# A hybrid attention and mixture-of-experts step: seven places for down matrices, and the second norm's rows spread by one-hot products

### Which function is being tuned?

```python
def hier_moe(h, rg_w, rg_b, re_w, re_b, w_gate, w_up, w_down):
    ...                       # each token picks one group of four, then two experts of eight in it
    y = jnp.zeros_like(t)
    for g in range(N_GROUPS):
        hid = jax.nn.silu(jnp.einsum('td,edf->tef', t, w_gate[g])) * jnp.einsum('td,edf->tef', t, w_up[g])
        y = y + jnp.einsum('tef,efd->td', hid * combine[:, g, :, None], w_down[g])
    return y.reshape(B, L, D)

def trunk_layer(x, c, gla_s0, k_cache, v_cache, slopes, p):
    sh1, sc1, gt1, sh2, sc2, gt2 = adaln(c, ada_w, ada_b)
    ...                       # projection, two kinds of attention, output projection
    x = layer_norm(DEEPNORM_ALPHA * x + gt1 * mix, ln1_g, ln1_b)
    h2 = x * (1 + sc2) + sh2
    x = layer_norm(DEEPNORM_ALPHA * x + gt2 * hier_moe(h2, rg_w, rg_b, re_w, re_b, w_gate, w_up, w_down), ln2_g, ln2_b)
```

### What was edited?

There are seven places in turn for the down matrices, and still five for gate and up. The sixth is `biasH`, free after the attention scores; the seventh, `down_w`, lies over `skT`, `gaT`, `svt` and a part of `skt`, free after the last product of the router. Expert 5's down matrix is now the first expert load in the queue, expert 6's comes behind expert 4's three, and the others keep their order. The second norm's scale and shift are loaded as 16 rows of 128 into `crow`. In the passes e = 12, 14, 16 and 18 of the expert loop TensorE spreads four of these rows each over all partitions, by products with a one-hot column, and ScalarE copies them into `modrt`. The block weights `wsl`, which stood in `modrt`, have a tile of their own.

```diff
     R = 5
+    RD = R + 2
+    LN2_AT = (12, 14, 16, 18)
...
-        ln2 = biasH[:, :, :].rearrange("p h n -> p (h n)").rearrange("p (a n) -> p a n", a=2)
+        with nc.sbuf_tensor("down_w", [P, KD * UC], f32) as down_w:
+            pass
...
+        ln2 = modrt[:, :].rearrange("p (a n) -> p a n", a=2)
...
-        wsl = modrt[:, 2 * D - 2 * NBLK:2 * D].rearrange("p (a b) -> p a b", a=2)
+        wsl = sb("wsl", [P, 2, NBLK])
...
+        def down_place(k):
+            return piece(k, 2) if k < R else biasH[:, :, :].rearrange("p h n -> p (h n)") if k == R else down_w[:, :]
...
-        ORDER = FIRST + [(e, r) for e in range(3, E) for r in range(3)]
+        ORDER = [(R, 2)] + FIRST + [(e, r) for e in (3, 4) for r in range(3)] + [(R + 1, 2)]
+        ORDER += [(e, r) for e in range(5, E) for r in range(3) if (e, r) not in ORDER]
...
             for e, r in ORDER:
-                k, n = e % R, e // R
-                if e < 2:
+                k, n = (e % R, e // R) if r < 2 else (e % RD, e // RD)
+                if e == R and r == 2:
+                    sp.wait_ge(s_ev, 4 * NT)
+                elif e == R + 1 and r == 2:
+                    sp.wait_ge(pe_wtb, 1)
+                elif e < 2:
...
-                        sp.wait_ge(pe_dn[k], b // R)
-                        load(e, k, 2)
+                        sp.wait_ge(pe_dn[b % RD], b // RD)
+                        load(e, b % RD, 2)
...
-            pool.wait_ge(s_ev, 4 * NT)
-            pool.dma_start(ln2[:, 0, :], ln2_g.to_broadcast([P, D])).then_inc(s_ln2, 16)
-            pool.dma_start(ln2[:, 1, :], ln2_b.to_broadcast([P, D])).then_inc(s_ln2, 16)
+            pool.dma_start(crow[0:KD, :], ln2_g[0, :].rearrange("(k p) -> k p", p=P)).then_inc(s_ln2, 16)
+            pool.dma_start(crow[KD:2 * KD, :], ln2_b[0, :].rearrange("(k p) -> k p", p=P)).then_inc(s_ln2, 16)
...
+                if e in LN2_AT:
+                    q = LN2_AT.index(e)
+                    act.wait_ge(ln2_ready, q + 1)
+                    act.activation(modrt[:, 512 * q:512 * (q + 1)], bank[7][:, :], ACT.Copy).then_inc(ln2_ev, 1)
...
+                if e in LN2_AT:
+
+                    q = LN2_AT.index(e)
+                    pe.wait_ge(s_ln2, 32)
+                    pe.wait_ge(ov_ready, 1)
+                    for c in range(4):
+                        mm = pe.matmul(bank[7][:, c * P:(c + 1) * P], ident[0:2 * KD, 4 * q + c:4 * q + c + 1].to_broadcast([2 * KD, P]),
+                                       crow[:, :], start=True, stop=True)
+                    mm.then_inc(ln2_ready, 1)
```

More of the change, by code:

```diff
@@ L270, in hymba_stream_step @@
         w_gu = [sem(f"gate_up_loaded{k}") for k in range(R)]
-        w_dn = [sem(f"down_loaded{k}") for k in range(R)]
+        w_dn = [sem(f"down_loaded{k}") for k in range(RD)]
         pe_gu = [sem(f"gate_up_done{k}") for k in range(R)]
-        pe_dn = [sem(f"down_done{k}") for k in range(R)]
+        pe_dn = [sem(f"down_done{k}") for k in range(RD)]
+        ln2_ready, ln2_ev = sem("ln2_products"), sem("ln2_broadcast")
         s_fin = [sem(f"final_rows{j}") for j in range(NT)]
@@ L437, in load @@
             def load(e, k, r):
-                dst = piece(k, r).rearrange("p (h k n) -> p h k n", h=2, k=4) if r < 2 else piece(k, r).rearrange("p (f n) -> p f n", f=NF)
+                dst = piece(k, r).rearrange("p (h k n) -> p h k n", h=2, k=4) if r < 2 else down_place(k).rearrange("p (f n) -> p f n", f=NF)
                 sp.dma_start(dst, expert_src(e, r)).then_inc(w_gu[k] if r < 2 else w_dn[k], 16)
@@ L643, in _ @@
                 pool.wait_ge(s_g[a], 16 * (E // 2) + 16)
-            pool.wait_ge(s_ln2, 32)
+            pool.wait_ge(ln2_ev, 4)
             for q, j in enumerate(FINAL[:-1]):
@@ L1335, in turn_h, with down @@
                 pe.transpose(bank[4][:, 0:P], hid[:, a, :], ident[:, :]).then_inc(pe_hT, 1)
-            def down(a, k, loaded, turned, free):
-                pe.wait_ge(w_dn[k], loaded)
+            def down(b, turned, free):
+                a, k = b % 2, b % RD
+                pe.wait_ge(w_dn[k], 16 * (b // RD + 1))
                 pe.wait_ge(hT_ev, turned)
@@ L1341, in down @@
                     pe.wait_ge(y_ev2, free)
-                w = piece(k, 2).rearrange("p (f n) -> p f n", f=NF)
+                w = down_place(k).rearrange("p (f n) -> p f n", f=NF)
                 for f in range(NF):
@@ L1360, in _ @@
                     b = e - 1
-                    down(b % 2, b % R, 16 * (b // R + 1), b + 1, b - 1 if b >= 2 else None)
+                    down(b, b + 1, b - 1 if b >= 2 else None)
+                if e in LN2_AT:
[6 more added lines that the diff above has]
+                    mm.then_inc(ln2_ready, 1)
             pe.wait_ge(ov_ready, 1)
@@ L1375, in _ @@
                             turn_x(b % 2, 16 * ((b + 2) // 2 + 1), b + 1)
-                        down(b % 2, b % R, 16 * (b // R + 1), b + 1, b - 1)
+                        down(b, b + 1, b - 1)
                     pe.wait_ge(xe_ev, min(E + 2 * i + 4, NBLK))
@@ L1857, in gated_rows @@
                 a = b % 2
-                dve.wait_ge(pe_dn[b % R], b // R + 1)
+                dve.wait_ge(pe_dn[b % RD], b // RD + 1)
                 if free is not None:
@@ L1896, in _ @@
                         gated_rows(b, 16 * (b // 2))
-            dve.wait_ge(s_ln2, 32)
+            dve.wait_ge(ln2_ev, 4)
             def spread(q):
```

### What did one profiled run look like?

One profiled execution on the slowest core, in us unless ns is written; L12 is line 12 of the kernel. 1 busy time (PEld: TensorE's weight loads), 2 busy tenths in 40 slices (PEclk: granted clock), 3 DMA queues, 4 the chain that ended last, 5 costly groups with the idle time before them and its releaser, 6 DMA issues.

```text
span 706.0 us, 10964 instructions
## 1 busy us (share of the span) xinstructions
PE 583.8 (83%) x4542; PEld 367.1 (52%) x4542; DVE 333.0 (47%) x600; ACT 143.6 (20%) x371; POOL 113.4 (16%) x151
## 2 busy tenths in 40 slices
PE   3779999899897588999855999988888878779891
PEld 2459999676774365445544655544444434435320
DVE  2473442464643564397588254443333343343455
ACT  1441441254333135011111100000000000000132
POOL 4000000100001022100022123322222222121313
PEclk9779999999999689999955899999999999999986
DMA  8991311001204989910299899999999999999172
GB/s 303 370 262 61 70 60 60 16 1 43 77 1 157 390 297 316 328 51 40 97 398 332 333 405 412 410 407 408 409 412 411 411 411 408 412 409 407 70 270 119
DMA packets 71289, 180.99 MB, mean 256 GB/s; under 512 B 21564, under 2 KB 25508, under 8 KB 66628
## 3 DMA queue, kind: packets, MB, share of 16 engines
q1 hardware_dynamic: 60612, 163.39, 61.7%
q0 software_dynamic: 7936, 14.09, 5.7%
q10 hardware_dynamic: 2688, 2.77, 1.1%
HBM read 176.25 MB, written 14.45 MB: 270 GB/s over the span
## 4 chain that ended last, share of the span: by engine, by line
PE 43%; SPq 28%; DVE 11%; DMA 9%; ACT 4%; issue 3%; ACTq 0%; DVEq 0%; POOLq 0%
SPq L439 27%; PE bank L977 8%; PE bank L1223 8%; PE bank L1044 6%; PE bank L1327 5%; DMA ring<-in_ada_w_dram 3%; DMA ring<-in_moe_w_up_dram 3%; PE bank L931 2%; PE bank L1345 2%; PE bank L1026 2%; DMA x_tok<-in_x_sample_dram 2%; PE bank L1068 1%; PE bank L1085 1%; DVE x_tok L1916 1%; PE bank L1386 1%
## 5 line engine op out<-in xcount | busy, mean ns | idle before, releaser
L1327 PE MATMUL bank<-late_w,xT 128*64 128x256 f32 x672 | 88.0, 418 | 22.8 <-DMA late_w<-in_moe_w_up_dram 19.9
L1327 PEld LDWEIGHTS bank<-late_w,xT 128*64 128x64 f32 x672 | 52.5, 145 | 64.5 <-DMA late_w<-in_moe_w_up_dram 30.5
L1848 DVE COPY xT<-bank 128x512 f32<-128x512 f32 x38 | 26.2, 692 | 120.5 <-PE bank L1313 119.9
L1327 PE MATMUL bank<-ring,xT 128*64 128x256 f32 x480 | 59.6, 401 | 13.8 <-DMA ring<-in_moe_w_up_dram 11.8
L866 ACT ACTIVATE sgl<-bank 128x128 f32<-128x128 f32 x36 | 10.0, 277 | 241.9 <-PE bank L1327 241.9
L1327 PEld LDWEIGHTS bank<-ring,xT 128*64 128x64 f32 x480 | 35.0, 139 | 42.4 <-DMA ring<-in_moe_w_up_dram 20.3
L618 POOL DMA_INDIRECT expert_rows<-ye,dsti x36 | 36.5, 1015 | 124.0 <-DVE ye L1867 124.0
L611 POOL DMA_INDIRECT xg<-h_scratch,srci x38 | 38.9, 1023 | 98.8 <-PE bank L1313 88.5
L1864 DVE SCALAR_TENSOR_TENSOR S<-bank,modrt,S 128x512 f32<-128x512 f32 x36 | 27.0, 750 | 32.6 <-PE bank L1345 32.3
L1345 PE MATMUL bank<-late_w,hT 128*64 128x512 f32 x168 | 40.7, 604 | 0.0
L1044 PE MATMUL bank<-ring_r,h_high 128*128 128x512 f32 (+1 forms) x140 | 38.2, 414 | 0.0
(11 more groups left out here) (330 smaller groups left out, 859.5 us busy)
## 6 DMA issues: line engine op xcount, KB each, us to landing
ring<-in_ada_w_dram SPq DMA_DIRECT2D x22, 1024.0 KB, 11.4
late_w<-in_moe_w_gate_dram SPq DMA_DIRECT2D x21, 1024.0 KB, 20.1
late_w<-in_moe_w_up_dram SPq DMA_DIRECT2D x21, 1024.0 KB, 22.0
late_w<-in_moe_w_down_dram SPq DMA_DIRECT2D x21, 1024.0 KB, 22.2
ring<-in_moe_w_down_dram SPq DMA_DIRECT2D x15, 1024.0 KB, 21.8
ring<-in_moe_w_gate_dram SPq DMA_DIRECT2D x15, 1024.0 KB, 20.2
ring<-in_moe_w_up_dram SPq DMA_DIRECT2D x15, 1024.0 KB, 22.3
ring<-in_w_in_dram SPq DMA_DIRECT2D x7, 1024.0 KB, 6.0
```

Source lines behind the costliest of these rows:

```text
L1327: mm = pe.matmul(bank[2 + a][f * C:(f + 1) * C, 0:2 * P], x, w[:, kk, f, :, :], start=(kk == 0), stop=(kk == KD - 1))
L1848: dve.tensor_copy(xT[:, a, :, :], bank[a][:, :].rearrange("p (k n) -> p k n", k=4)).then_inc(xe_ev, 1)
```

### How long did it take before?

| what | value |
|---|---|
| time, median of 3 runs | 710.9 us (707.65 to 714.23) |
| time of the profiled execution | 707.77 us |
| its span in the profile | 706.0 us |
| TensorE busy | 583.8 us, 83% of the span |
| VectorE busy | 333.0 us, 47% |
| ScalarE busy | 143.6 us, 20% |
| data moved by DMA | 180.99 MB, mean 256 GB/s |

### Did it help?

Faster: a run takes 1.2% less time than it did.

The changed kernel takes 702.81 us (median of 10 runs, 698.46 to 708.16), against 711.71 us for the kernel before, measured beside it. The ratio is 0.9881 with a 95% interval of 0.985 to 0.9912: 8.5 us faster, between 6.3 and 10.7. The profiled execution took 701.64 us with a span of 699.9 us, 6.1 us under the span of before.

A forecast was written before the change was run, and what follows sets the result against it. The prediction took weight traffic to bound the expert stage. It added 2.6 us for expert 5's early down matrix and 2.7 us for closed gaps: 5.3 us, from 710.9 to about 705.5 us, range 700 to 709.5.

The forecast's parts named there:

- the stage is bound by weight traffic: Expert stage: DMA engines full at 409 GB/s from about 450 us; gate and up products wait 19.9 us for `late_w` matrices.
- Expert 5's down matrix in idle time: Issued near 281 us, it lands in the hole between 310 and 320 us: 1.05 MB, 2.6 us less to move later.
- The gaps in the loading near 390 and 400 us: Expert 6's early down matrix and an earlier gate of expert 6 fill them: 1.5 to 4 us, 2.7 likeliest.
- a new gap of 1 us: In the expert loads, about 1 us was expected to stay empty until block 2's product is done.
- the second norm's broadcasts, gone, lay before the bound stretch: 0: Removing the second norm's two broadcasts was claimed to gain nothing, as they lay before the stretch bound by loading.
- The one-hot products: 16 products of 128 columns, 0.16 us each, about 2.6 us of TensorE in passes where it waits for weights; end unaffected.
- The way to a slower end: Early loads of experts 5 and 6 delay the first blocks' matrices by two loads, 5 us: 716 us; chance of slower 0.05.
- The tail is unchanged: The work at the kernel's end was expected to take as long as before.

### Why was the prediction right, and which term it lacked?

The kernel became 8.5 us faster (interval 6.3 to 10.7), where 5.3 us were forecast; more than 1% faster, which came, had been given a chance of 0.33. The main cause is the one that was named: from about 350 us on the expert weights set the pace, and the change took bytes and idle time out of that stretch. From the issue of expert 0's gate to the last landing it fell from 307.2 to 300.05 us, by 7.2 us. A second cause, put at nothing in the prediction, shortened a load near 224 us by about 2.5 us, of which 0.9 to 1.8 us were left when the expert loads began.

Beside the two kernels five variants were traced, once each: the old kernel with only the norm's short rows; this with a new order of loads too; and the changed kernel with expert 5's down matrix loaded late, without the seventh place, and with the two broadcasts put back. The share is the busy share of the DMA engines, 1.03 where they are full; idle time is what it lacks to that.

- That the stage is bound by weight traffic was right: the DMA engines move 409 GB/s between 450 and 500 us before and after, and TensorE's waits for up matrices fell from 31.7 to 28.1 us without going away. The prediction named those in `late_w` alone; these fell from 19.9 to 13.4 us, and those in `ring` rose from 11.8 to 14.7.
- Expert 5's down matrix in idle time was put at 2.6 us. With its load moved back behind expert 4's, the stretch was 302.0 us, 2.0 more; with the idle time of each taken off, the three kernels that load it early stand at 295.8 to 296.2 us and the four others at 298.3 to 299.0. So 2.1 to 3.2 us: right.
- The gaps in the loading near 390 and 400 us were put at 2.7 us, between 1.5 and 4. There were 4.45 us of idle time between 375 and 415 us before and 0.95 after: 3.5 us, of which 0.35 lie in the window from 380 us, ahead of the two gaps. Without the seventh place 3.0 us stayed idle and the stretch was 1.3 to 2.1 us longer, so this place is worth that much. Issuing gate and up without waiting for a down product brought the share at the second gap from 0.77 and 0.93 to 1.00 and 1.03 with five places, 1.6 us. The term was somewhat small, because a new gap of 1 us was counted against it that did not come: the share is 1.03 where it was expected.
- The 7.2 us add up: over the whole stretch the idle time fell from 8.25 to 3.8 us, 4.4 us, and the stretch less its idle time from 299.0 to 296.2 us, for 1 MB less that it moved. Of the 4.4 us, 0.9 lie outside 375 to 415 us, where no load was moved to fill a gap; idle time there was 2.9 to 3.8 us in the seven traces, and no run ties it to the change.
- The step that failed is "the second norm's broadcasts, gone, lay before the bound stretch: 0". They lay before the expert stage, but in another stretch that loading bound: they were issued at 222 us on GpSimd's queue, just as the weights of the modulation were being loaded on SyncE's, and one of these loads was on the chain that ended last. That load took 13.06 us before, 10.31 to 10.66 in five kernels without broadcasts, and 13.41 with the broadcasts put back into the changed kernel. Their 1.05 MB at 409 GB/s are 2.6 us. With only this part of the change the kernel took 706.63 us against 710.94 (ratio 0.9938, 0.9904 to 0.9973). Not all of the 2.5 us reaches the expert loads: from the start of that load to the issue of expert 0's gate it was 124.3 us before and 124.2 with the broadcasts back, and 122.5 to 123.3 without them, 0.9 to 1.8 less. And the times do not show this part in the changed kernel: with the broadcasts back its ratio to before was 0.9907 (0.9866 to 0.9948), without them 0.9881 (0.985 to 0.9912). The Trainium skill says in "DMA: Bandwidth & Descriptors", section "Issuing engines are not separate DMA queues", that transfers started by different engines run on the same 16 DMA engines and interleave; the traces agree, by the 2.4 to 3.1 us that the two GpSimd broadcasts cost a SyncE load.
- The one-hot products were put at 2.6 us of TensorE, off the path. One part took 1.15 us, four of them 4.6, more than was said, and off the path: with this part alone the stretch of loads did not grow (305.9 us against 307.2).
- The way to a slower end, that the early loads delay what the first blocks need, did not happen. The load of expert 5's gate, which waits for block 0's product, was issued 43.3 us behind that of expert 0's, against 44.9 before; block 0's product met a higher clock there, which is a part of that.
- "The tail is unchanged" holds for the work. From the last landing to the end it took 49.9 us before, 50.0 to 50.3 in the five other kernels, and 51.9 in the profile of the changed kernel, whose last products met a lower clock (0.84 from 650 to 655 us, 1.00 before). One trace can't say that the change did that.

The spans of the two profiles differ by 6.1 us only. The load near 224 us gave 2.45, the stretch of expert loads 7.2, the tail took 2.0, and 1.5 more went on the way between the two, about what one product of the output projection lost (15.52 instead of 13.83 us). In the other four kernels without the broadcasts a part went too, in one place or another; what takes it no run shows. Of the kernel before, the profiled run (707.77 us) was 3.9 us under the median of its runs, of the changed kernel (701.64 us) 1.2 us under.

### What carries over to other kernels?

A load is free only where nothing waits for what it pushes back; look at the DMA engines' share where it is issued and behind it, whichever engine issues it, and not only in the stage that the change is about. Expert 5's down matrix went out into windows with a share of 1.03 and 1.04, and the nearly idle time behind them paid for it; the broadcasts went out where the path stood on a load, and cost that load 2.4 to 3.1 us. A queue that issues in order lets a load that waits for its place hold back those behind it: more places for the matrix that is freed last, or an order that puts it behind, close the gap, and a place that is free early also takes bytes out of the full stretch. The Trainium skill says in "DMA: Bandwidth & Descriptors", section "Anatomy of one DMA — SWDGE (gpsimd) path", that a wait on a semaphore is made by the issuing sequencer ahead of dispatch and not by the DMA engines; here the gate of expert 6 left 8.5 us behind that of expert 5 while a waiting down load stood between the two, and 5.4 us behind with that load moved, also where the order was all that changed in the loading.

### What did the runs show of the hardware that was not expected?

TensorE's clock moves parts of the path by as much as the parts that were tested. Two like groups of products of the output projection in the chain of the changed kernel:

```profile
309.50 13.81 PE bank L1240 x32
...
326.90 15.52 PE bank L1240 x32
```

The 32 products of a group took 13.81 and 15.52 us; the granted clock was 0.87 from 320 to 330 us, after TensorE had been busy for 9.26 of 10 us or more in every window since 280 us. So the fall came while the engine worked. In the kernel before the clock stayed at 1.00 in the windows from 280 to 350 us, with as much work. The distance from the last load of modulation weights to the issue of expert 0's gate was 68.5 us before and in three of the other kernels, and 69.5 to 70.3 in three, the changed kernel among them. What decides when the clock falls no run here shows. In the wait behind the router the granted clock was 0.50, the lower of the two levels (1.2 of 2.4 GHz); block 0's product took 5.10 us in the changed kernel (0.62 from 385 us, 1.00 from 390 us) and 6.35 us without the seventh place (0.50 and 0.56), and the issue of expert 5's gate, which waits for it, moves with it.
